# Modulation rows in one instruction per vector, gate2 inside FFN 0, and a re-ordered start

### What is the reference?

```python
mod = jax.nn.silu(c) @ w_ada + b_ada                      # c: (8, 1024), w_ada: (1024, 6144)
shift1, scale1, gate1, shift2, scale2, gate2 = split(mod, 6)
h = rms_norm(x, norm1_pre) * (1.0 + scale1) + shift1      # x: (8, 4096, 1024)
z = h @ w_in                                              # 1024 -> 1536: u, v, pool
y_a = gelu(u) * (causal(w_spatial) @ layer_norm(gelu(v)) + b_spatial)   # chunks of 128, 4 heads
y_b = (trailing_mean(z_b, windows 2, 4, 8, 16) - z_b) @ w_pool + b_pool # times pool_scale
mix = concat([y_a, y_b]) @ w_out
x = x + gate1 * rms_norm(mix, norm1_post)
h = rms_norm(x, norm2_pre) * (1.0 + scale2) + shift2
f = square(relu(h @ w_fc1)) @ w_fc2                       # 1024 -> 4096 -> 1024
x = x + gate2 * rms_norm(f, norm2_post)
```

### What was edited?

VectorE takes the four rows of a vector in one instruction over all 128 partitions; the other partitions hold zeros, so a PSUM memset and a memset of rows_sb are new, and the broadcast of a gate picks its row by a block of `selb`. The vector of gate2, its row and its broadcast go from ahead of FFN 0 into its first step, where slab buffer 0 is now also free only after that. The order of the loads and of the stages ahead of FFN 0 is another, the mixer of tile 4 stands one or two steps earlier in FFN 0, the stores of the last tiles stand behind two more slab loads, and the first half of the last residual stands ahead of the second half's small steps.

```diff
@@ stages
-                                (5, "F"), (5, "P4"), (7, "G0"), (8, "G1")):
+                                (5, "F"), (5, "P4"), (6, "G0"), (6, "G1")):
                     at[jp].append((st_, 3))
             if i + 4 < NT:
-                b = 9 if i == 0 else 7
-                for jp, st_ in ((4, "A1"), (5, "A2"), (b, "B"), (b + 1, "C"), (b + 1, "P0"), (b + 2, "D"), (b + 2, "P1"),
+                b = 7
+                for jp, st_ in ((2 if i == 0 else 4, "A1"), (3 if i == 0 else 5, "A2"), (b, "B"), (b + 1, "C"), (b + 1, "P0"), (b + 2, "D"), (b + 2, "P1"),
                                 (b + 3, "E"), (b + 3, "P2")):
...
-                at[13 if i == 0 else 11].append(("J", i + 1))
+                at[11].append(("J", i + 1))
             if i + 4 < NT:
                 at[b + 4].append(("P3", i + 4))
-                at[b + 5].append(("F", i + 4))
+                at[12 if i == 0 else 13].append(("F", i + 4))
@@ sync_program
             for n in range(4):
                 sp_ada(e, n)
             sp_x_load(e, 0)
+            for n in range(4, 8):
+                sp_ada(e, n)
+            sp_x_load(e, 1)
             e.dma_start(out=vg[:, 0, :], in_=wspT_d[:, :]).then_inc(S["l_ws"], 16)
             e.dma_start(out=Bt[:].rearrange("p h t -> p (h t)"), in_=bspb_d[:, :]).then_inc(S["l_bt"], 16)
-            for n in range(4, 7):
-                sp_ada(e, n)
-            sp_x_load(e, 1)
-            sp_ada(e, 7)
+            e.wait_ge(S["g_init"], 5)
             for j in range(4):
                 e.dma_start(out=rows_sb[32 * j:32 * j + 1, :, :].rearrange("p r n -> p (r n)"),
                             in_=rows_d[j:j + 1, :]).then_inc(S["l_rw"], 16)
+            e.wait_ge(S["l_winu"], 16)
             sp_x_load(e, 2)
...
-                if i > 0 and q == 2:
+                if i > 0 and i + 4 < NT and q == 2:
                     sp_store(e, i - 1)
-                    if i + 4 < NT:
-                        sp_x_load(e, i + 4)
+                    sp_x_load(e, i + 4)
+                elif i > 0 and i + 4 >= NT and q == 4:
+                    sp_store(e, i - 1)
@@ gpsimd_program
-            e.memset(mrow, 0.0).then_inc(S["g_init"], 1)
+            e.memset(rows_sb, 0.0).then_inc(S["g_init"], 1)
...
+                e.memset(selb[32 * j:32 * j + 1, j, :], 1.0).then_inc(S["g_init"], 1)
             e.wait_ge(S["l_wa7"], 16)
             e.dma_start(out=w_u[:], in_=winu_d.rearrange("p (k n) -> p k n", k=8)).then_inc(S["l_winu"], 16)
             e.dma_start(out=w_v[:], in_=winv_d.rearrange("p (k n) -> p k n", k=8)).then_inc(S["l_winv"], 16)
-            e.dma_start(out=w_out_sb[:], in_=wout_d.rearrange("p (k n) -> p k n", k=8)).then_inc(S["l_wout"], 16)
...
+            for st_, t in (("P1", 0), ("P2", 0), ("P3", 0), ("F", 0)):
+                pool_stage(e, st_, t)
+            e.wait_ge(S["l_wa3"], 32)
+            e.dma_start(out=w_out_sb[:], in_=wout_d.rearrange("p (k n) -> p k n", k=8)).then_inc(S["l_wout"], 16)
...
             pool_fc1(e, 0)
             pool_fc1(e, 1)
-            e.wait_ge(S["d_row"], 24)
+            e.wait_ge(S["d_row"], 6)
             pool_slab(e, 0)
@@ pe_transposes
-            elif kind == 1 and t == 3 or kind == 2 and t == 0:
-                e.wait_ge(S["d_gm"], 6)
+            elif kind == 1 and t == 3:
+                e.wait_ge(S["d_gm"], 5)
+            elif kind == 2 and t == 0:
+                e.wait_ge(S["d_gm"], 4)
@@ pe_gate
-            for hf in range(2):
-                ins = e.matmul(ps[:, hf, :], lhsT=ones, rhs=rl[:].rearrange("p a n -> p (a n)")[:, hf * 512:(hf + 1) * 512],
+            for j in range(4):
+                ins = e.matmul(ps[:, j // 2, (j % 2) * 256:(j % 2) * 256 + 256], lhsT=selb[:, j, :], rhs=mrow,
                                start=True, stop=True)
@@ tensor_program
             pe_stage(e, "C", 1)
+            pe_ada_vector(e, 2)
             pe_stage(e, "B", 2)
             pe_stage(e, "D", 2)
-            pe_ada_vector(e, 2)
             pe_stage(e, "E", 2)
             pe_stage(e, "F", 1)
+            pe_gate(e, 2)
             pe_stage(e, "C", 2)
-            pe_gate(e, 2)
...
             pe_stage(e, "G1", 1)
-            pe_ada_vector(e, 5)
             pe_stage(e, "G0", 2)
+            pe_stage(e, "J", 0)
             pe_stage(e, "G1", 2)
-            pe_stage(e, "J", 0)
-            pe_gate(e, 5)
             for i in range(NT):
...
                     ins.then_inc(S["p_fc1"], 1)
+                    if n == 0:
+                        pe_ada_vector(e, 5)
...
                     for st_, t in at[jp]:
                         pe_stage(e, st_, t)
+                    if n == 0:
+                        pe_gate(e, 5)
@@ dve_row
-        def dve_row(e, step, n):
-            v, j = divmod(n, 4)
-            at = slice(32 * j, 32 * j + 1)
-            e.wait_ge(S["p_ada"], n + 1)
-            src = ps[at, FB[v % 2], 0:256]
+        def dve_row(e, step, v):
+
+            e.wait_ge(S["p_ada"], 4 * v + 4)
+            src = ps[:, FB[v % 2], 0:256]
...
-                step.up(e.tensor_tensor(out=mrow4[at, j, :], in0=src, in1=rows_sb[at, r, :], op=ALU.add))
+                step.up(e.tensor_tensor(out=mrow, in0=src, in1=rows_sb[:, r, :], op=ALU.add))
                 step.wait(e)
-                e.tensor_tensor(out=mrow4[at, j, :], in0=mrow4[at, j, :], in1=rows_sb[at, r + 1, :],
-                                op=ALU.mult).then_inc(S["d_row"], 1)
+                e.tensor_tensor(out=mrow, in0=mrow, in1=rows_sb[:, r + 1, :], op=ALU.mult).then_inc(S["d_row"], 1)
                 return
-            e.tensor_copy(out=mrow[at, :], in_=src).then_inc(S["d_row"], 1)
+            e.tensor_copy(out=mrow, in_=src).then_inc(S["d_row"], 1)
@@ vector_program
             step = Count(S["d_step"])
+            e.memset(ps[:, 4:6, 0:256], 0.0).then_inc(S["d_psz"], 1)
...
             dve_stage(e, step, "G1", 0)
+            dve_stage(e, step, "I1", 0)
+            dve_row(e, step, 4)
+            dve_modulation(e, 1)
             dve_stage(e, step, "P4", 2)
-            dve_stage(e, step, "A1", 3)
-            for n in range(16, 20):
-                dve_row(e, step, n)
-            dve_modulation(e, 1)
+            dve_stage(e, step, "I2", 0)
             dve_stage(e, step, "G0", 1)
-            dve_stage(e, step, "I1", 0)
             dve_stage(e, step, "G1", 1)
-            dve_stage(e, step, "I2", 0)
-            for n in range(20, 24):
-                dve_row(e, step, n)
-            dve_stage(e, step, "G0", 2)
-            dve_stage(e, step, "G1", 2)
             e.wait_ge(S["d_mc"], 4)
             dve_stage(e, step, "J", 0)
+            dve_stage(e, step, "G0", 2)
+            dve_stage(e, step, "A1", 3)
+            dve_stage(e, step, "G1", 2)
             dve_stage(e, step, "A2", 3)
```

More of the change, by code:

```diff
@@ L63 @@
     "a_sqm", "a_relu", "a_sqf",
-    "d_sc", "d_wp", "d_fold", "d_row", "d_mc", "d_bt", "d_bb", "d_step", "d_r1", "d_r2", "d_h1", "d_h2", "d_t1", "d_t2",
+    "d_psz", "d_sc", "d_wp", "d_fold", "d_row", "d_mc", "d_bt", "d_bb", "d_step", "d_r1", "d_r2", "d_h1", "d_h2", "d_t1", "d_t2",
     "d_zc", "d_s2", "d_pf", "d_rv", "d_vn", "d_ev", "d_gm", "d_rm", "d_res", "d_gf", "d_rf", "d_resf",
@@ L160, in build @@
         ones = hid_f[:, 544:672]
-        mrow4 = rl[:].rearrange("p a (b n) -> p (a b) n", b=2)
+        selb = rl[:, 1, :].rearrange("p (j m) -> p j m", j=4)
         mrow = gp2[:, 0:256]
@@ L370, in gpsimd_program @@
             e.dma_start(out=w_v[:], in_=winv_d.rearrange("p (k n) -> p k n", k=8)).then_inc(S["l_winv"], 16)
-            e.dma_start(out=w_out_sb[:], in_=wout_d.rearrange("p (k n) -> p k n", k=8)).then_inc(S["l_wout"], 16)
-            e.wait_ge(S["g_init"], 9)
+            e.wait_ge(S["g_init"], 13)
             e.wait_ge(S["l_ws"], 16)
@@ L377, in gpsimd_program @@
                             channel_multiplier=-1).then_inc(S["g_mask"], 1)
-            for st_, t in (("P1", 0), ("P2", 0), ("P3", 0), ("F", 0), ("P1", 1), ("P2", 1), ("P3", 1), ("F", 1),
-                           ("P1", 2), ("P2", 2), ("P3", 2), ("F", 2)):
+            for st_, t in (("P1", 0), ("P2", 0), ("P3", 0), ("F", 0)):
+                pool_stage(e, st_, t)
+            e.wait_ge(S["l_wa3"], 32)
+            e.dma_start(out=w_out_sb[:], in_=wout_d.rearrange("p (k n) -> p k n", k=8)).then_inc(S["l_wout"], 16)
+            for st_, t in (("P1", 1), ("P2", 1), ("P3", 1), ("F", 1), ("P1", 2), ("P2", 2), ("P3", 2), ("F", 2)):
                 pool_stage(e, st_, t)
@@ L515, in pe_stage @@
                     w(e, "d_gm", 2 * t)
+                    w(e, "a_t2", 1 if t == 2 else 0)
+                    w(e, "d_t2", 1 if t == 2 else 0)
                 else:
@@ L553, in pe_ada_vector @@
         def pe_ada_vector(e, v):
-            w(e, "d_row", 4 * (v - 1))
+            w(e, "d_row", v - 1)
             for j in range(4):
@@ L566, in pe_columns @@
             at = VEC_COL[VEC[v]]
-            e.wait_ge(S["d_row"], 4 * v + 4)
```

(84 more changed lines are left out.)

### What did one profiled run look like?

The page is one execution under the profiler, slowest core; times in us unless marked ns, Lnnn a source line. Parts: engine busy times, 40 slices in busy tenths (PEclk is TensorE's granted clock), DMA queues, the critical chain, the costliest instruction groups (busy, mean ns, idle before and its releaser), DMA issues.

```text
span 1383.2 us, 26662 instructions; the slowest of 8 cores (1366.8 to 1383.2 us)
## 1 busy us (share of the span) xinstructions
PE 1297.6 (94%) x9018; PEld 846.3 (61%) x9018; DVE 586.7 (42%) x1405; ACT 472.0 (34%) x873; POOL 397.8 (29%) x411
## 2 busy tenths in 40 slices
PE   4869798989999999999999999999999999999996
PEld 2444364546666676767666666766676766666663
DVE  1357725163363535263544536353536444212122
ACT  1242332223343433424343434334243432232221
POOL 0112123132333224142423232231424233323231
PEclk9989787779999999999999999999999999999998
DMA  9998979853343525344343435252534434455453
GB/s 259 280 255 244 167 154 190 177 164 126 125 167 106 183 93 183 102 154 141 124 168 124 168 95 183 98 183 101 166 124 138 153 123 153 144 169 176 152 180 111
DMA packets 54573, 217.85 MB, mean 158 GB/s; under 512 B 6180, under 2 KB 6308, under 8 KB 49832
## 3 DMA queue, kind: packets, MB, share of 16 engines
q1 hardware_dynamic: 50264, 194.09, 42.5%
q0 software_dynamic: 4176, 22.05, 10.3%
HBM read 213.01 MB, written 25.17 MB: 172 GB/s over the span
## 4 chain that ended last, share of the span: by engine, by line
PE 73%; DVE 8%; DMA 8%; issue 5%; SPq 2%; ACT 2%; DVEq 1%; POOL 0%; ACTq 0%; POOLq 0%
PE ps L539 27%; PE ps L655 26%; PE ps L520 7%; PE ps L469 4%; PE ps L479 4%; PE ps L450 3%; DMA fc2buf<-w_fc 3%; DMA fc_sb<-wada 2%; DMA w_v<-w_inv 2%; DMA fc2buf<-fc2s 1%; DVE hP L872 1%; PE ps L432 1%; DMA fc2s<-fc2buf 1%; SPq L261 1%; ACT junk L731 1%
## 5 line engine op out<-in xcount | busy, mean ns | idle before, releaser
L539 PE MATMUL ps<-fc2buf,hid 128*128 128x512 bf16 x2048 | 488.7, 385 | 20.0 <-DMA fc2buf<-w_fc 16.4
L655 PE MATMUL ps<-hP,fc_sb 128*128 128x256 bf16 x4096 | 494.0, 275 | 0.0
L398 POOL TENSOR_TENSOR hid<-rl 128x512 bf16<-128x512 f32 x256 | 283.2, 1108 | 648.5 <-ACT rl L815 625.1
L655 PEld LDWEIGHTS ps<-hP,fc_sb 128*128 128x128 bf16 x4096 | 402.9, 99 | 87.0 <-issue 3.9
L539 PEld LDWEIGHTS ps<-fc2buf,hid 128*128 128x128 bf16 x2048 | 201.2, 99 | 222.5 <-issue 40.5
L815 ACT ACTIVATE rl<-ps 128x512 f32<-128x512 f32 x256 | 152.4, 595 | 346.8 <-PE ps L655 346.6
L520 PE MATMUL ps<-w_out_sb,yT 128*128 128x512 bf16 x448 | 104.1, 387 | 0.4 <-DVE xb L959 0.4
L1121 DVE TENSOR_TENSOR tmp<-ps,gp 128x1024 f32<-128x1024 f32 x16 | 19.6, 1225 | 187.3 <-ACT junk L825 187.3
L343 POOL TENSOR_TENSOR tmp<-tmp 128x265 f32<-128x265 f32 (+1 forms) x78 | 50.4, 647 | 147.8 <-DVE tmp L884 142.2
L683 ACT ACTIVATE hP<-ps,mc 128x256 bf16<-128x256 bf16 x128 | 61.7, 562 | 62.2 <-PE ps L432 55.5
L939 DVE TENSOR_SCALAR sm<-sm 128x2 f32<-128x2 f32 x16 | 4.7, 291 | 182.3 <-ACT vg L726 182.3
(11 more groups left out here) (102 smaller groups left out, 974.3 us busy)
## 6 DMA issues: line engine op xcount, KB each, us to landing
fc2buf<-fc2s SPq DMA_DIRECT2D x240, 512.0 KB, 3.5
fc_sb<-wada SPq DMA_DIRECT2D x24, 1024.0 KB, 24.2
xb<-x SPq DMA_DIRECT2D x32, 512.0 KB, 5.9
out<-xb SPq DMA_DIRECT2D x32, 512.0 KB, 2.9
fc_sb<-w_fc POOLq DMA_DIRECT2D x8, 1024.0 KB, 21.2
fc2buf<-w_fc POOLq DMA_DIRECT2D x16, 512.0 KB, 9.5
fc2s<-fc2buf SPq DMA_DIRECT2D x16, 512.0 KB, 6.2
w_out_sb<-w_out POOLq DMA_DIRECT2D x1, 2048.0 KB, 39.2
```

Source lines behind the costliest of these rows:

```text
L398: e.tensor_tensor(out=hid[:, n % 3, :], in0=rl[:, jp % 2, :], in1=rl[:, jp % 2, :], op=ALU.mult).then_inc(S["g_hid"], 1)
L539: ins = e.matmul(ps[:, 2 * s + hf, :], lhsT=hid[:, n % 3, jj * T + s * 128:jj * T + (s + 1) * 128], rhs=fc2buf[:, sl, jj, hf * 512:(hf + 1 ...
L655: ins = e.matmul(ps[:, FB[jp % 2], jj * T:(jj + 1) * T], lhsT=fc1_sb[:, jp // 4, k, (j % 8) * 128:(j % 8 + 1) * 128], rhs=h2T[:, k, :], st ...
```

### What were the times without the change?

| what | value |
|---|---|
| time, median of 3 runs | 1379.21 us (1378.51 to 1379.62) |
| the profiled execution | 1384.72 us; span of its slowest core 1383.2 us |
| spans of the 8 cores | 1366.8 to 1383.2 us |
| PE (TensorE matmuls) busy | 1297.6 us, 94% of the span |
| DVE (VectorE) / ACT (ScalarE) / POOL (GpSimd) busy | 586.7 / 472.0 / 397.8 us |
| mean granted TensorE clock, slowest core | 0.962 |
| first fc1 matmul of FFN 0 | 171.85 us after the span's start |

### What was predicted before the run?

Small VectorE work and DMA were taken to bound the start, TensorE what follows, with fc2 slabs the limit in FFN 0. The terms 12 - 4 + 1 = 9 us gave 1370 us, range 1360 to 1379.

### Faster or slower?

Run time stayed within half a per cent, up by 0.35%.

The changed kernel takes 1382.64 us in the median of 18 executions, the kernel before 1379.29 us in as many. The ratio is 1.0035 (95% interval 1.0021 to 1.0048): slower by 0.35%, where 1370 us were forecast. In a later series it was 1.0052 (1.0036 to 1.0068).

The account below looks back on a forecast made before the run.

Parts of the forecast that it names:

- the sum: Whole kernel: 12 us gained ahead of FFN 0, 4 given back, 1 from later stores: 9 us, so 1370 us.
- 12 of 19.2 us of TensorE's waits for VectorE go: Ahead of FFN 0: VectorE's chain loses 15 to 20 us, but TensorE's own work caps the gain at 12 us.
- only moved: gate2's vector, 3.63 us of matmuls, and its broadcast go into FFN 0, counted as no saving.
- 4 us of it given back in FFN 0: Inside FFN 0: slab 0 waits for gate2's row, slabs 1 and 2 behind it, fc1 chunks meet them; 4 us lost.
- The slab waits, which were to grow: Inside FFN 0: TensorE's waits for fc2 slabs, 16.4 us in four places before, with 4 us counted as given back.
- Late stores worth 1 us: Last tiles: later stores free the slab loads of some waits, gaining 1 us.
- The chain behind the last matmul: End of the kernel: this chain keeps its length.
- The way to a slower kernel that was named: First three slabs and fc1 loads meet in full DMA queues: slab waits double by 16 us, 1383 us; slower chance 0.07.

### Why was the prediction wrong?

**The main cause of the measured outcome is one edit: stage F, the spatial mixing, of tiles 5 to 15 stands at step 13 of the FFN that carries it, in place of step 12.** With that line alone undone, the changed kernel took 1372.43 us beside its own 1382.22 us and the 1375.20 us of the kernel before, all on one chip; with that line alone put into the kernel before, the cores with a mean granted clock of 0.972 or more took 10.9 us more. The cost is some 0.9 us in each of eleven tiles: VectorE comes to F only after it has waited for the pooling adds, GpSimd waits for F, and the square behind F's product comes 0.76 us late to fc2 (in all TensorE has 24 waits for squares, 12.3 us; the kernel before has none in these tiles, but 3.5 us of small waits for VectorE, which are gone). The Trainium skill, "PSUM — Partial Sum Buffer", section "Engine vs sequencer instructions", says that the queues of ScalarE, VectorE and GpSimd are strict FIFO. The trace agrees: a square whose input was ready at 666.93 us started at 671.23 us, behind the product of F.

**The step that failed** is the sum's reach: it took the change to act ahead of FFN 0, inside it and in the last tiles, and put the steady tiles at nothing without giving a reason. The diff writes the new place as `12 if i == 0 else 13`, which looks like an edit of tile 0; but the place of before was b + 5 with b = 7 in every later tile, so 12, and the tiles that moved are the eleven others. A term of 10 us was missing. It is not all of the miss: with F put back the kernel is 2.8 us faster than the one before (1372.43 against 1375.20 us), not the 9 us of the sum. The term that was mis-sized most is what FFN 0 gives back, 4 us forecast and 12.8 us measured.

**FFN 0 starts 12 us earlier, as 12 of 19.2 us of TensorE's waits for VectorE go**: the number was hit in part by luck. The first activation of FFN 0 came at 162.4 us for 174.3, on cores at equal clock. But the 12 us were to come from the waits alone, while the products of gate2, which also leave the stretch, were said to be only moved. With gate2's vector, row and broadcast put back ahead of FFN 0, it starts at 165.8 us: 8.5 us earlier than before is what all the other edits bring, and the other 3.4 us are those of gate2's own work, which FFN 0 has to do instead. The single row instruction takes 0.42 us for 1.77 us, yet the wait ahead of the columns did not fall, it grew from 7.6 to 8.9 us.

**4 us of it given back in FFN 0**: mis-sized. FFN 0 took 12.8 us longer, so tile 1 begins at 292.1 us, no earlier than the 291.1 us of before. gate2 inside FFN 0, with the first slabs asked for behind its row, is the larger part: put back, it makes FFN 0 shorter by 8.4 us (130.3 to 121.9 us) and the start later by 4.7 us (161.1 to 165.8 us), and a core's span shorter by 2.9 us with F at step 13, by 4.0 us with F at step 12. The forecast counted slabs there and no work of TensorE, but TensorE is busy for 8.8 us more in FFN 0 (102.9 for 94.1 us), and with gate2 put back 6.6 us of that are gone (96.6 for 103.2 us). The slab waits, which were to grow, fell from some 21 to some 8 us on the cores at equal clock; asking for the first slab 18 us earlier brought the last one forward by 5.4 us. The other 4 us or so by which FFN 0 is longer were not split by a run. That they are set by the ring of fc2 slabs is an argument and not shown; it fits that putting the mixers of tiles 3 and 4 back to their old steps, which takes away the place where TensorE waited 7.9 us, changed a core's span by 0.3 to 2 us only.

**Late stores worth 1 us**: mis-sized. From tile 12 to the end the changed kernel took 242.4 us for 247.2 us. Of the 4.8 us, 4.1 us lie between the first activations of tiles 12 and 15, where TensorE's slab waits of before, 2.1 to 4.8 us on cores 4 to 7, are gone. No run had the stores alone, and the order of the residual halves, which changed in every tile, may have a share. The chain behind the last matmul kept its length as forecast, 12.5 us for 12.7 us.

**The way to a slower kernel that was named**, the slab waits doubled by 16 us, did not happen: they fell, and other waits stood in their place. The outcome came from a term that was in neither list.

### What carries over to other kernels?

Before an edit of a software pipeline's table is costed, expand the table for one steady iteration in both versions and compare: a shift of one step that repeats in eleven tiles outweighs a stage of the start. The place of a stage on one engine also decides what every in-order queue does while it waits; here F filled a wait of VectorE, and one step later it stood behind it. And an early start is worth only what the next stage does not give back: count the work that is moved into it at the clock it will find there, and ask when the last transfer of the stage can be asked for, not the first.

### What did the runs show of the hardware?

Some executions have a stretch at a granted clock of 0.81. It can be on all four cores of a die, as on cores 0 to 3 in the profiled execution of the kernel before, or on two neighbouring cores while the other two of the same die stay out of it. In one execution of the kernel with F back, the windows of core 0 (start and end, busy time of each engine, granted clock, DMA share, GB/s) read

```profile
185.00:210.00 25.00, 24.82 (x147) 15.60 (x147) 9.51 (x30) 9.28 (x19) 8.96 (x13) 0.81 0.85 159
230.00:280.00 50.00, 48.22 (x307) 31.83 (x311) 22.09 (x51) 16.42 (x33) 18.11 (x22) 0.81 0.82 169
300.00:340.00 40.00, 39.65 (x239) 25.48 (x242) 16.25 (x42) 14.12 (x25) 8.33 (x8) 0.81 0.40 132
345.00:600.00 255.00, 251.08 (x1772) 169.55 (x1801) 118.80 (x279) 96.50 (x182) 80.84 (x81) 1.00 0.41 135
```

and of core 2

```profile
185.00:210.00 25.00, 20.92 (x148) 13.75 (x145) 10.87 (x32) 9.29 (x19) 10.61 (x16) 1.00 0.89 183
...
300.00:340.00 40.00, 40.00 (x289) 27.28 (x287) 15.29 (x41) 16.43 (x28) 8.90 (x9) 1.00 0.46 147
```

Here cores 4 to 7 had the stretch as well. It is over by 345 us, and costs a core about 12 us (medians of the two levels of the kernel before: 1369.8 and 1381.7 us). The Trainium skill, "TensorE: Matmul & The Clock Gate", section "Seeing it yourself", tells of a third state at 13/16 of the full clock, which takes a whole die and holds while the load lasts. The size agrees, 0.81. That it takes the whole die agrees with some dies and not with these rows, where two cores of a die had it and two had not; that it lasts as long as the load does not agree: it ended while TensorE was 98% busy (251.08 of the 255 us after it). Why some series had it often (42 of 80 spans of one kernel at that level, and 20 lower still) and others hardly ever (2 of 80 spans of the same kernel later) stays open. For a change of a few tenths of a per cent it has to be taken out of a comparison first.
